# A hybrid encoder layer on eight cores: the recurrence's input scale from a tanh of half the exponent, the input norm applied by POOL, and another order of the first steps, the roots and the last scans

## What was changed

The third transcendental of a unit is a tanh of half the exponent, and the exp for `state` falls away. (1 + a) is multiplied into `inflow` by DVE, from `decay`, and `root` takes the tanh alone, so it waits for ACT's own work. `inflow` and the PSUM banks have a semaphore of their own, `gate_in`. Normalising a token tile is POOL's from block 2 on (11 tiles and the halo), right behind its coefficients. Tiles of a block are spread one to a step (before: two in the first, one in the second, one in the third). Three low halves of weights go from DVE to POOL. In the first four steps the convolution goes ahead of the splits and statistics, and PE's product ahead of its gates; later, gates go one unit to a step, scans ahead of gating, and the root ahead of the evacuation. In PROJECT, the root, u and scans are placed between the projections in another way.

```diff
-POOL_JOBS = {JOB_V[1], JOB_V[3], JOB_OUT + 5, JOB_OUT + 7}
+POOL_JOBS = {1, 3, JOB_GATES, JOB_V[1], JOB_V[3], JOB_OUT + 5, JOB_OUT + 7}
...
-PROJECT = [("gate", 18), ("w", 6), ("chunk", 0), ("group", 0), ("group", 1), ("w", 7), ("gate", 19),
-           ("chunk", 1), ("group", 2), ("group", 3), ("w", 8), ("root", 4), ("u", 16), ("u", 17), ("u", 18), ("u", 19),
-           ("scan", 16), ("scan", 17), ("scan", 18), ("scan", 19), ("zero", 0),
-           ("chunk", 2), ("group", 4), ("w", 9), ("group", 5), ("chunk", 3), ("w", 10), ("group", 6),
+PROJECT = [("gate", 18), ("w", 6), ("chunk", 0), ("w", 7), ("gate", 19), ("root", 4), ("group", 0), ("group", 1),
+           ("u", 16), ("u", 17), ("u", 18), ("u", 19), ("zero", 0), ("scan", 16),
+           ("chunk", 1), ("w", 8), ("group", 2), ("group", 3), ("scan", 17),
+           ("chunk", 2), ("w", 9), ("group", 4), ("group", 5), ("scan", 18), ("chunk", 3), ("scan", 19), ("w", 10), ("group", 6),
...
         b, c = divmod(s, NA)                       # norm_tiles
         if b + 2 < NBLK:
             tiles = list(TILE_OF_BLOCK[b + 2])
-            return (tiles[0:2], tiles[2:3], tiles[3:4], [])[c]
+            return (tiles[0:1], tiles[1:2], tiles[2:3], tiles[3:4])[c]
...
                 g.tensor_scalar(z_shift[0:r, i, :], mean_var[0:r, i, 0:1], rstd[0:r, i, :], -1.0,
                                 ALU.mult, ALU.mult).then_inc(z_coef, 1)
+                if n >= FRONT_TILES:
+                    a = z_slot(t)[0:r, :]
+                    pool.wait_ge(z_coef, n + 1)
+                    g.tensor_scalar(a, a, rstd[0:r, i, :], z_shift[0:r, i, :], ALU.mult, ALU.add
+                                    ).then_inc(z_pool, 1)
...
             for s in range(UNITS):                 # POOL
                 for b, k in turn_blocks(s):
                     h_low(b, k)
+                now = recur_units(s, 5)
+                for i in now[:1]:
+                    input_u(i)
                 xl_head(s)
+                for i in now[1:]:
+                    input_u(i)
+                xc_low(s)
                 for _ in norm_tiles(s):
                     norm_of(done_norm)
                     done_norm += 1
-                now = recur_units(s, 5)
-                for i in now[:1]:
-                    input_u(i)
-                xc_low(s)
-                for i in now[1:]:
-                    input_u(i)
...
                 nc.scalar.activation(decay[:, c, 0:n], r, ACT.Exp, scale=rt(0), bias=rt(0))
-                nc.scalar.activation(state[:, c, 0:n], r, ACT.Exp, scale=rt(1), bias=rt(1))
-                nc.scalar.activation(r, r, ACT.Tanh, scale=rt(2), bias=rt(2)).then_inc(gate_act_done, 1)
+                nc.scalar.activation(state[:, c, 0:n], r, ACT.Tanh, scale=rt(1), bias=rt(1)).then_inc(gate_act_done, 1)

             def root(b):
                 n = BLOCKS[b][1]
-                act.wait_ge(recur_ready, NA * b + NA)
+                act.wait_ge(gate_act_done, NA * b + NA)
...
             for s in range(UNITS):                 # ACT
-                for b, k in turn_blocks(s):
-                    h_high(b, k)
-                for i in gate_units(s):
-                    gates(i)
-                for _ in norm_tiles(s - 1) if s else ():
-                    normalise(done_norm)
-                    done_norm += 1
-                xl_evacuate(s)
+                if s < NA:
+                    xl_evacuate(s)
+                    if s >= 2:
+                        gates(s - 2)
+                    for b, k in turn_blocks(s):
+                        h_high(b, k)
+                else:
+                    for b, k in turn_blocks(s):
+                        h_high(b, k)
+                    gates(s - 2)
+                    if (s - 5) % NA == 0:
+                        root((s - 5) // NA)
+                    xl_evacuate(s)
...
-                v.scalar_tensor_tensor(inflow[:, c, 0:n], bank(6 + s % 2)[:, 0:n], 1.0, xc[s % 3][:, 0:n],
-                                       ALU.add, ALU.mult)
-                v.scalar_tensor_tensor(state[:, c, 0:n], state[:, c, 0:n], 1.0, bank(4 + s % 2)[:, 0:n],
-                                       ALU.add, ALU.mult).then_inc(recur_ready, 1)
+                own_inflow = inflow[:, c, 0:n]
+                v.scalar_tensor_tensor(own_inflow, bank(6 + s % 2)[:, 0:n], 1.0, xc[s % 3][:, 0:n],
+                                       ALU.add, ALU.mult).then_inc(gate_in, 1)
+                dve.wait_ge(gate_in, s + 1)
+                v.scalar_tensor_tensor(own_inflow, decay[:, c, 0:n], 1.0, own_inflow, ALU.add, ALU.mult
+                                       ).then_inc(recur_ready, 1)
...
-            rates()
             weights_lo(JOB_GATES)
             for s in range(UNITS):                 # DVE
-                for b, k in turn_blocks(s):
-                    h_partial(b, k)
-                for i in gate_units(s)[:-1]:
-                    gated(i)
-                for i in recur_units(s, 6):
-                    scan(i)
+                if s < NA:
+                    convolve(s)
+                    if s >= 2:
+                        gated(s - 2)
+                    for b, k in turn_blocks(s):
+                        h_partial(b, k)
+                else:
+                    for b, k in turn_blocks(s):
+                        h_partial(b, k)
+                    for i in recur_units(s, 6):
+                        scan(i)
+                    gated(s - 2)
+                    convolve(s)
+                if s == 0:
+                    rates()
                 for _ in norm_tiles(s):
                     stats_of(done_norm)
                     done_norm += 1
-                for i in gate_units(s)[-1:]:
-                    gated(i)
-                convolve(s)
...
                 if s >= NA:                        # PE
                     for b, k in turn_blocks(s):
                         turn(b, k)
-                if s >= 2:
+                if s >= NA:
                     gates(s - 2)
                 if s:
                     xl_product(s)
+                if 2 <= s < NA:
+                    gates(s - 2)
                 if s < NA:
                     for b, k in turn_blocks(s):
                         turn(b, k)
```

More of the change, by code:

```diff
@@ L280, in program @@
     mask_sel = m.little("mask_sel", [3, P], F32R)
-    rate = m.little("rate", [4, NA])
+    rate = m.little("rate", [2, NA])
     soft = m.little("softplus_tmp", [4, NA])
@@ L341, in program @@
     w_hi_done, w_lo_dve, w_lo_pool = map(sem, ("w_hi_done", "w_lo_dve", "w_lo_pool"))
-    (var_ready, rstd_ready, z_coef, z_ready, z1_ready, turned, h_hi_done, h_part_done, h_lo_done, h_plain_done, b0_split, xl_done, xl_in, xl_ready,
-     conv_done, xc_hi_done, xc_lo_done, gates_done, gate_act_done, recur_ready, root_done, u_done,
+    (var_ready, rstd_ready, z_coef, z_ready, z1_ready, z_pool, turned, h_hi_done, h_part_done, h_lo_done, h_plain_done, b0_split, xl_done, xl_in, xl_ready,
+     conv_done, xc_hi_done, xc_lo_done, gates_done, gate_act_done, gate_in, recur_ready, root_done, u_done,
      scan_done) = map(sem, (
-        "var_ready", "rstd_ready", "z_coef", "z_ready", "z1_ready", "turned", "h_hi_done", "h_part_done", "h_lo_done",
+        "var_ready", "rstd_ready", "z_coef", "z_ready", "z1_ready", "z_pool", "turned", "h_hi_done", "h_part_done", "h_lo_done",
         "h_plain_done", "b0_split", "xl_done", "xl_in", "xl_ready", "conv_done", "xc_hi_done", "xc_lo_done", "gates_done",
-        "gate_act_done", "recur_ready", "root_done", "u_done", "scan_done"))
+        "gate_act_done", "gate_in", "recur_ready", "root_done", "u_done", "scan_done"))
     (pool_const, soft_act, rates_ready, proj_done, proj_hi, proj_lo, mask_done, q_halo_done, res_row, carried, y_lru_done,
@@ L381, in wait_place @@
                 eng.wait_ge(h_lo_done, (NBLK - PLAIN) * KD)
-                eng.wait_ge(recur_ready, UNITS - 2)
+                eng.wait_ge(gate_in, UNITS - 2)
         elif j in JOB_V:
@@ L429, in wait_turn_read @@
             eng.wait_ge(h_part_done, i - KD * PLAIN + 1)
+    FRONT_TILES = len(TILE_OF_BLOCK[0]) + len(TILE_OF_BLOCK[1])
     def wait_norm(eng, n):
@@ L434, in wait_norm @@
             eng.wait_ge(z1_ready, 1)
+        elif n >= FRONT_TILES:
+            eng.wait_ge(z_pool, n - FRONT_TILES + 1)
         else:
@@ L449, in recur_units @@
         return [NA * b + 2 * c, NA * b + 2 * c + 1] if b >= 0 and c < 2 else []
[L451 to L455, removed]
     NORM_ORDER = [t for b in range(2) for t in TILE_OF_BLOCK[b]] + [
@@ L629, in input_u @@
                 pool.wait_ge(root_done, b + 1)
+                pool.wait_ge(recur_ready, s + 1)
                 g.tensor_tensor(out=state[:, c, 0:n], in0=state[:, c, 0:n], in1=inflow[:, c, 0:n],
@@ L635, in _ @@
                 norm_of(n)
+            weights_lo(1)
             done_norm = N0 + len(TILE_OF_BLOCK[1])
             norm_of(N0)
-            for k in range(KD):
-                h_low(0, k)
+            weights_lo(3)
```

(10 more changed lines are left out.)

## The computation

```python
def layer_norm(x, g, b):
    ...
    y = (xf - mu) * lax.rsqrt(var + LN_EPS)
    ...
def rg_lru(x, w_a, b_a, w_x, b_x, lam):
    r = jax.nn.sigmoid(... w_a ... + b_a)
    i = jax.nn.sigmoid(... w_x ... + b_x)
    log_a = -LRU_C * r * jax.nn.softplus(-lam)
    a = jnp.exp(log_a)
    mult = jnp.sqrt(-jnp.expm1(2.0 * log_a))
    u = mult * (i * x)
    ...    # h[t] = a[t] * h[t-1] + u[t] over 2048 tokens
...
h = layer_norm(x, ln_in_g, ln_in_b)       # 2048 tokens, 1024 channels
xl = causal_dwconv(xl, lconv_w, lconv_b)  # width 4
y_lru = rg_lru(xl, w_a, b_a, w_x, b_x, lam) * jax.nn.gelu(gl)
```

## Where the time went without the edit

| | before |
| --- | --- |
| time, median of 3 (lowest to highest) | 606.22 us (605.51 to 606.82) |
| time of the profiled execution | 605.59 us |
| its span on the slowest core | 603.8 us |
| PE busy | 531.5 us (88%) |
| DVE busy | 435.6 us (72%) |
| ACT busy | 331.9 us (55%) |
| POOL busy | 202.3 us (34%) |
| chain of waits, by engine | PE 65%, DVE 13%, ACT 11%, issue 5%, POOL 3% |

### Its profile

One profiled execution on the slowest core, in us unless ns is written; L12 is line 12 of the kernel. 1 busy time (PEld: TensorE's weight loads), 2 busy tenths in 40 slices (PEclk: granted clock), 3 DMA queues, 4 the chain that ended last, 5 costly groups with the idle time before them and its releaser, 6 DMA issues.

```text
span 603.8 us, 8586 instructions; the slowest of 8 cores (601.7 to 603.8 us)
## 1 busy us (share of the span) xinstructions
PE 531.5 (88%) x3151; PEld 479.8 (79%) x3151; DVE 435.6 (72%) x705; ACT 331.9 (55%) x512; POOL 202.3 (34%) x295
## 2 busy tenths in 40 slices
PE   2675999796999969999879989969999999999991
PEld 2564987695878869888768978869999999999980
DVE  5966799977677386840377855569888888888847
ACT  4667899898487636611356652137565555555510
POOL 1432548747352160422033341012223332233202
PEclk9786999799899979999978999979999999999996
DMA  8802080000002424332012145086666555555301
GB/s 245 285 2 104 2 274 5 2 0 1 1 2 66 136 60 150 105 80 61 9 36 71 35 118 196 1 203 189 182 210 200 183 190 183 181 193 187 110 1 69
DMA packets 18512, 65.30 MB, mean 108 GB/s; under 512 B 2195, under 2 KB 2595, under 8 KB 18470
## 3 DMA queue, kind: packets, MB, share of 16 engines
q1 hardware_dynamic: 18470, 64.75, 34.7%
HBM read 63.69 MB, written 1.05 MB: 107 GB/s over the span
## 4 chain that ended last, share of the span: by engine, by line
PE 65%; DVE 13%; ACT 11%; issue 5%; POOL 3%; DMA 1%; SPq 0%; DVEq 0%; POOLq 0%; ACTq 0%
PE pair L192 15%; PE pair L193 15%; PE pair L194 15%; PE pair L1611 10%; PE pair L1564 5%; DVE xc L1036 2%; PE pair L1507 2%; ACT hT_hi L759 1%; DMA ident<-in_ident 1%; DVE neg_max L1238 1%; POOL state L630 1%; PE pair L1391 1%; DVE stats L988 1%; ACT state L811 1%; DVE stats L989 1%
## 5 line engine op out<-in xcount | busy, mean ns | idle before, releaser
L192 PE MATMUL pair<-h1T_hi,ffn_hi 128*128 128x258 f32 x352 | 101.0, 287 | 0.5 <-DVE h1T_lo L1285 0.5
L193 PE MATMUL pair<-h1T_lo,ffn_hi 128*128 128x258 f32 x352 | 100.4, 285 | 0.0
L194 PE MATMUL pair<-h1T_hi,ffn_lo 128*128 128x258 f32 x352 | 100.4, 285 | 0.0
L750 ACT ACTIVATE ffn_hi<-raw 128x1024 fp32r<-128x1024 f32 x66 | 69.8, 1060 | 54.3 <-PE pair L1611 31.4
L733 POOL TENSOR_SCALAR up<-up,cols 128x2 f32<-128x2 f32 x44 | 50.0, 1137 | 136.4 <-ACT up L957 136.4
L981 DVE TENSOR_TENSOR ffn_lo<-raw,ffn_hi 128x1024 fp32r<-128x1024 f32 x66 | 80.4, 1221 | 13.7 <-ACT ffn_hi L750 13.6
L192 PEld LDWEIGHTS pair<-h1T_hi,ffn_hi 128*128 128x128 f32 x352 | 67.7, 192 | 1.4 <-DVE h1T_lo L1285 0.6
L193 PEld LDWEIGHTS pair<-h1T_lo,ffn_hi 128*128 128x128 f32 x352 | 67.9, 193 | 0.9
L194 PEld LDWEIGHTS pair<-h1T_hi,ffn_lo 128*128 128x128 f32 x352 | 67.5, 192 | 0.0
L192 PE MATMUL pair<-hT_hi,wxl_hi 128*128 128x384 f32 (+2 forms) x160 | 59.4, 371 | 2.7 <-DVE hT_lo L1017 2.6
L193 PE MATMUL pair<-hT_lo,wxl_hi 128*128 128x384 f32 (+2 forms) x160 | 58.6, 366 | 0.0
(11 more groups left out here) (208 smaller groups left out, 1390.5 us busy)
## 6 DMA issues: line engine op xcount, KB each, us to landing
raw<-in_weights SPq DMA_DIRECT2D x95, 512.0 KB, 4.8
z<-in_x SPq DMA_DIRECT2D x16, 512.0 KB, 6.1
gain<-in_ln_g SPq DMA_DIRECT2D x2, 512.0 KB, 7.9
shift<-in_ln_b SPq DMA_DIRECT2D x2, 512.0 KB, 8.5
gain<-in_ln_in_g SPq DMA_DIRECT2D x1, 512.0 KB, 9.0
shift<-in_ln_in_b SPq DMA_DIRECT2D x1, 512.0 KB, 10.7
b_out<-in_b_out SPq DMA_DIRECT2D x1, 512.0 KB, 3.8
near_a<-in_near SPq DMA_DIRECT2D x1, 512.0 KB, 6.0
```

The lines of the kernel that those rows point to most:

```text
L192: pe.matmul(out, w_hi, x_hi, start=start, stop=False)
L193: pe.matmul(out, w_hi, x_lo, start=False, stop=False)
L194: return pe.matmul(out, w_lo, x_hi, start=False, stop=stop)
L750: nc.scalar.activation(hi, raw[:, j % RAW_SLOTS, :], ACT.Copy, scale=weight_scale(j)).then_inc(w_hi_done, 1)
```

## Measured

Slower: a run takes 6.3% more time than it did.

The changed kernel took 643.83 us (median of 4 runs, 643.11 to 644.13) where the kernel before took 606.52 us beside it: a ratio of 1.0627 (95% interval 1.0613 to 1.064). It is 37.3 us slower. The profiled execution's span is 642.3 us.

A forecast was written before the change was run, and what follows sets the result against it. PE was taken to set the pace, with about 25.7 us of waits to win back. The terms 6 + 1 + 4 + 4 - 5 gave 10 us, plus about 2 from ACT: 12 us off, 594 us, range 584 to 604.

The forecast's parts named there:

- the sum: Whole kernel: 6 + 1 + 4 + 4 - 5 = 10 us off, about 2 more where ACT was full: 12 us, 594 us.
- PE sets the pace and stands still for others: Where the change acts: PE's largest waits, 7.9, 6.8, 5.9 and 5.1 us, bound the gain at about 25.7 us.
- The 6.0 us wait for xc_lo in the first steps goes: First steps: convolution leads and PE has another product ahead of the gates, 6 us; low weights off DVE, 1 more.
- The 5.2 us wait behind a root: PE's wait behind a root should mostly vanish, as the root no longer waits for DVE: 4 us.
- The 5.1 us wait for ring_lo: PE's wait stood behind four scans in a row, which are now spread: 4 us.
- The late fourth tile: Statistics just ahead of PE's transposes: later wait on z grows some 5 us, earlier hidden in the first steps' gain.
- POOL's norm takes 2 us: POOL's norm of 1024 columns: estimated 2 us, twice its 1.04 us for 512, against 1.26 on ACT.
- ACT's relief of 22 to 24 us: ACT's queue loses an exp a unit and 11 norms; little on PE's path; about 2 us where ACT was full.
- The strongest way to slower: Late fourth tile stalls PE 10 us in both places, POOL with 22 us more is waited for: about 610 us; slower 0.12.

## Afterwards

### Why the prediction was wrong

I forecast 594 us (584 to 604), 12 us faster than before; it came out 37.3 us slower.

**The main cause of the outcome** is the new order of the norm's work on DVE and POOL. DVE takes a tile's statistics behind the convolution instead of ahead of it, and POOL makes the coefficients and the norm at the end of the step, ahead of the next step's head of `xl`, which the next convolution needs. So convolution, statistics, coefficients, norm and head run one behind another. That took 11 to 12.6 us in three of the four steps of 512 columns, where before such a step took 7.2 to 9.5 us. With that order alone undone the changed kernel took 621.8 us instead of 643.8, and with that order alone put into the kernel before, that kernel took 622.0 us instead of 606.0. The second cause is the spread of the tiles: the fourth tile of a block is normalised in the last step ahead of PE's transposes of it. With the old spread alone the changed kernel took 631.2 us, and with both undone 616.0 us, so the two together are 27.9 of the 37.3 us. They overlap: the order is worth 22.0 us with the new spread and 15.3 with the old one, the spread 12.6 us with the new order and 5.9 with the old one.

**The step that failed** is the sum. On its side of losses stood only POOL's norm and 5 us for the late tile; the round trip between DVE and POOL had no term, so moving the statistics behind the convolution and the coefficients to the end of the step was put at nothing. It was worth 22.0 us.

Point by point:

- *PE sets the pace and stands still for others, so the change can win back about 25.7 us of its waits.* I added up PE's waits as a store that only gets emptied, and priced each moved operation by its own duration. I never walked the new order of DVE and POOL from one convolution to the next. All the pieces of the ring could be read in the diff: `stats_of` moved behind `convolve`, `norm_of` to the end of POOL's loop, `xl_head` in the next turn. In the changed kernel the waits on z alone were 26.5 us, where they had been 7.9.
- *The 6.0 us wait for xc_lo in the first steps goes: 6 us, and 1 for the low weights.* The wait did shrink to 1.2 us in the first steps, but a wait of 14.5 us for hT_lo took its place (7.7 us with the norm's order and the spread undone): the convolution that now leads, and the gating behind it, stand ahead of the splits that PE's transposes wait for. The first four units took 46.5 us instead of 33.6, and with the norm's order undone 37.6 us, still 4 us more than before. The first convolution starts at 29.2 instead of 30.3 us, which may be the 1 us for the weights; but PE also waited 2.8 us for the low weights on POOL, which it had not done before, and no run separates these.
- *The 5.2 us wait behind a root: 4 us.* The wait itself is gone, but units 12 to 16 take 34.4 us where they took 34.2. From 154 to 260 us, waits of 4.4 us on xc_lo and 3.1 us on h_part stand in its place. A root that starts earlier on ACT bought nothing.
- *The 5.1 us wait for ring_lo: 4 us.* It fell to 3.2 us, but from unit 19 on the kernel took 419.8 us, before 419.2. Nothing was gained.
- *The late fourth tile costs 5 us at its second place, and the first is hidden.* The mechanism was right. With the norm's order undone, undoing the new spread too gave 5.9 us, near the forecast. Under the new order it gave 12.6 us, and PE stood 16.0 us there instead of 9.6: the convolution ahead of the tile's statistics was itself late.
- *POOL's norm takes 2 us.* It took 1.36 us (15.0 us for 11), so POOL's load was over-, not underrated. With ACT applying the norm again the time was the same, 643.5 us, as the ring then went over ACT.
- *ACT's relief of 22 to 24 us is worth 2 us.* The rows of the kernel before give more relief, 14.4 us for the exp of 20 units and 13.9 us for 11 norms. ACT's busy time fell by 25 us, and no stretch of the kernel got shorter for it by more than 1.1 us.
- *The strongest way to slower, about 610 us*, named the late tile and a full POOL as what steps wait for. The tile was one part of it. But POOL was not full: in the worst stretch, 140 to 150 us, it was busy 6.5 of 10 us. It was waited for because of its place in the order.

About 10 us stay open. With order and tiles both undone the kernel took 616.0 us against 605.8. The trace of that kernel points at three parts of the change. POOL is busy 34.7 of 40 us in steps 8 to 11 with its new norms, and PE waits 13.2 us for xc_lo where it waited 6.8. The new order of the first steps makes PE's transposes wait 14.0 us for hT_lo where it was 4.6. The low weights on POOL cost PE 4.9 us of waits where it had none. None of these three was undone by a run, and DVE's second gating operation, which now multiplies `inflow` by 1 + a, is a fourth candidate.

### What to carry to other kernels

When work moves inside a loop that several engines walk through in fixed order, follow one item round the loop in the new order, across the engines, until it meets itself: the sum of that round trip is a floor for the step, and it can rise while every engine gets less work. Put the first half of a handoff (here the statistics) ahead of the long operation of the step and its second half behind what the next step needs first. When a change is placed in a profile, take one operation that each step has and compare its start times; here that showed in one table that all of the loss lay in steps 0 to 11, and that none of the other parts of the change shortened anything by more than 1.1 us.

### What the runs showed of the hardware

DVE operations got longer when POOL worked beside them, though their size was the same. The second gating operation used to read PSUM (`state` and a bank) and took 544 ns at 384 columns; it now reads `decay` and `inflow`, both in SBUF, and took 737 ns on average. One with nothing beside it and one with POOL's norm, in the changed kernel's timeline (start us, us):

```profile
71.72 0.42 DVE L1064 SCALAR_TENSOR_TENSOR inflow<-decay,inflow 128x256 f32<-128x256 f32 x1
...
81.14 1.29 DVE L1064 SCALAR_TENSOR_TENSOR inflow<-decay,inflow 128x256 f32<-128x256 f32 x1
```

```profile
80.96 1.20 POOL L582 TENSOR_SCALAR z<-z,rstd,z_shift 128x1024 f32<-128x1024 f32 x1
```

The norm held POOL from 80.96 to 82.16 us; the DVE operation, 0.42 us by itself, began at 81.14 and ended at 82.43, just behind it. In the same way the first tap of a convolution took 1.55 us instead of 0.76 at 135.48 us, with POOL's product from 135.45 to 136.47 beside it; the second and third took 0.76 each. The Trainium skill, on the page "SBUF — State Buffer", section "Who interferes with whom", says that a DVE instruction with two inputs in SBUF and a GpSimd instruction that reads SBUF exclude each other for a whole instruction, and that whichever issues first goes first. The trace agrees in these places in that DVE's operation ends only behind POOL's: 1.29 us instead of 0.42, 1.55 instead of 0.76. It ends 0.27 and 0.56 us behind it, though, less than the 0.42 and 0.76 us that it takes alone, and the trace does not tell why. The kernel before has such places too (one of its convolutions of 384 columns took 2.98 us instead of 1.93, from 144.21 us, with POOL's product from 144.19 to 145.46 beside it); how much of the open 10 us is due to them was not measured.
